# A weight ring of twelve units, a norm's factors spread by TensorE, and two query units loaded in the head

## The diff under test

The ring has twelve slots. The room for them comes from `ln_par`, which is gone, and from buffers that now share their place (`v_row`, `oT`, `pick`, `picked`). The factors of the first norm of block a are loaded in the place of the queries; those of its second norm are laid over the keys by TensorE from `ln_par_b`, a quarter of the columns at a time, in the groups 28, 32, 36 and 40, and copied by ScalarE two groups later. All eight expert query units are loaded before the keys, and two of the four query units of layer 1 behind k/v. The other two and the output product's four wait for the landing of v row 157 of 160 (counted from 0) instead of the last dot of layer 0.

```diff
--- before.py
+++ after.py
@@ -63,7 +63,7 @@
 
 
 UNIT = 2048
-RING = 10
+RING = 12
 XT_PARTS = 4
 U_F, U_Q, U_I, U_G, U_O0, U_PQ0, U_KV, U_WQ, U_O1, U_PQ1, N_UNITS = np.cumsum(
     [0, 4, 4, 4, 4, 4, 8, 2, 4, 4, 8]).tolist()
@@ -100,6 +100,8 @@
 QUERY_STEPS = {2: 0, 4: 1, 8: 4, 11: 5, 17: 6, 21: 7}
 SCORE_STEPS = {7: 0, 14: 2, 24: 3}
 COPY_BEHIND = 2
+
+LN_STEPS = {28: 0, 32: 1, 36: 2, 40: 3}
 
 
 def gates_of(u, h1):
@@ -154,7 +156,7 @@
 
         W = overlaid("ring", [("raw", [P, RING, UNIT], F32)], [("lo", [P, RING, UNIT], F32R)])
         ring = W.raw
-        ln_par, ln_par_b = sb("ln_par", [P, 2, D]), sb("ln_par_b", [P, 2, QUART])
+        ln_par_b = sb("ln_par_b", [P, 2, QUART])
         h_a, h_b = sb("h_a", [P, D]), sb("h_b", [P, QUART])
         ident, iota = sb("ident", [P, P]), sb("iota", [P, WIN])
         fold = sb("fold", [P, OWN])
@@ -174,11 +176,10 @@
             "main",
 
             [("xT_t", [P, DC, SEQ], F32), ("fT", [P, HEADS, SEQ], F32), [[("kT", [P, HEADS, SEQ], F32)], [("sq", [P, D], F32)]],
-             [[("decT", [P, HEADS, SEQ], F32)], [("o_row", [P, 2, D], F32)]], ("qT", [P, HEADS, WIN], F32), ("gT", [P, HEADS, WIN], F32),
-             ("v_row", [P, 2, D], F32),
+             [[("decT", [P, HEADS, SEQ], F32)], [("o_row", [P, 2, D], F32)]], [[("qT", [P, HEADS, WIN], F32)], [("oT", [P, HEADS, WIN], F32)]], ("gT", [P, HEADS, WIN], F32),
 
              [[("w_hi", [P, HI_RING, UNIT], F32R), ("xT_hi", [P, DC, SEQ], F32R), ("xT_lo", [P, DC, SEQ], F32R)],
-              [("kl_row", [P, 2, D], F32), ("state", [P, 5, D], F32), ("oT", [P, HEADS, WIN], F32),
+              [("v_row", [P, 2, D], F32), ("kl_row", [P, 2, D], F32), ("state", [P, 5, D], F32),
                ("att", [P, HEADS, WIN], F32)]],
              ("o_rms", [P, 2, HEADS], F32),
              ("past", [P, HEADS], F32), ("first", [P, SEQ], F32), ("tmp", [P, SEQ], F32),
@@ -188,15 +189,14 @@
              ("ang", [P, 2, HALF], F32), ("rnd", [P, 2, HALF], F32), ("red", [P, 2, HALF], F32),
              ("ones", [P, P], F32)],
 
-            [("hT", [P, DC, WIN], F32), ("keys_t", [P, NHC, NKEYS], F32), ("u_rows", [P, ROWS, D], F32),
+            [("hT", [P, DC, WIN], F32), [[("keys_t", [P, NHC, NKEYS], F32)], [("ln_1", [P, 2, D], F32)]], ("u_rows", [P, ROWS, D], F32),
              [[("v_rows", [P, ROWS, D], F32)],
-              [("kT2", [P, KVH, WIN], F32), ("logit", [P, KVH, WIN], F32), ("prob", [P, KVH, WIN], F32)]], ("sc", [P, 5, 4, NKEYS], F32), ("cut", [P, 4, NKEYS], F32),
+              [("kT2", [P, KVH, WIN], F32), ("logit", [P, KVH, WIN], F32), ("prob", [P, KVH, WIN], F32)]], ("sc", [P, 5, 4, NKEYS], F32), [[("cut", [P, 4, NKEYS], F32)], [("picked", [P, SLOTS, TOPK], F32)]],
              ("val", [P, 4, TOPK], F32), ("ix_u", [P, 4, TOPK], U32), ("ix", [P, 4, TOPK], F32),
-             [[("cand", [P, 2, TOPK * TOPK], F32)], [("pT_b", [P, KVH, P], F32)]],
+             [[("cand", [P, 2, TOPK * TOPK], F32)], [("pT_b", [P, KVH, P], F32)], [("pick", [P, SLOTS, TOPK], F32)]],
              [[("cand_cut", [P, 2, TOPK * TOPK], F32)], [("aoT", [P, DC, OWN], F32)]],
              ("top_s", [P, 2, TOPK], F32), ("top_j", [P, 2, TOPK], U32), ("j_int", [P, 2, SLOTS], U32),
-             ("j_f", [P, 2, SLOTS], F32), ("pick", [P, SLOTS, TOPK], F32), ("picked", [P, SLOTS, TOPK], F32),
-             ("key_sel", [P, 2, SLOTS], F32), ("gate", [P, UNITS, SLOTS], F32), ("gsum", [P, 2], F32),
+             ("j_f", [P, 2, SLOTS], F32), ("key_sel", [P, 2, SLOTS], F32), ("gate", [P, UNITS, SLOTS], F32), ("gsum", [P, 2], F32),
              ("expert", [P, UNITS, SLOTS], I32), ("dot", [P, UNITS, SLOTS], F32),
              ("gelu", [P, UNITS, SLOTS], F32), ("weight", [P, ROWS, P], F32), ("kv_a", [P, 2 * KV], F32),
              ("rt", [P, 4, KVH, HALF], F32), ("rmax", [P, KVH], F32), ("nmax", [P, KVH], F32),
@@ -204,7 +204,7 @@
         )
 
         C = overlaid(
-            "queries", [("q_t", [P, NHC, WIN], F32)],
+            "queries", [("q_t", [P, NHC, WIN], F32)], [("ln_0", [P, 2, D], F32)],
             [[[("kv_b", [P, 2 * KV], F32)], [("q1_t", [P, NHC, OWN], F32)]],
              ("kv_sum", [P, 2 * KV], F32), ("q_row", [P, QUART], F32),
              ("q4T", [P, KVH, GRP, OWN], F32), ("pT_a", [P, KVH, P], F32), ("q1_row", [P, 512], F32)])
@@ -244,6 +244,7 @@
         h_turned, hT_ready, hA_ready, h_spread = (
             sem("h_turned"), sem("hT_ready"), sem("hA_ready"), sem("h_spread"))
         q_copied, sc_ready, sc_copied = sem("q_copied"), sem("sc_ready"), sem("sc_copied")
+        ln_spread, ln_copied = sem("ln_spread"), sem("ln_copied")
         mixed_a, q1st_done, q1st_copied, sc1st_ready, sc1st_copied = (
             sem("mixed_a"), sem("q1st_done"), sem("q1st_copied"), sem("sc1st_ready"), sem("sc1st_copied"))
         gate_in, gate_exp, expert_ready = sem("gate_in"), sem("gate_exp"), sem("expert_ready")
@@ -288,9 +289,9 @@
                     sp.wait_ge(unit_done, u - RING + 1)
                 sp.dma_start(ring[:, u % RING, :], stream[u]).then_inc(w_in[u % RING], 16)
 
-            def load_ln(k):
+            def load_ln():
                 for a in range(2):
-                    sp.dma_start(ln_par[:, a, :], ln[k, a:a + 1, :].rearrange("a d -> (a d)")
+                    sp.dma_start(C.ln_0[:, a, :], ln[0, a:a + 1, :].rearrange("a d -> (a d)")
                                  .partition_broadcast(P)).then_inc(par_in, 16)
 
             def load_ln_b(k):
@@ -305,26 +306,27 @@
             sp.dma_start(ring[:, 0, UNIT // 2:], stream[0][:, UNIT // 2:]).then_inc(w_in[0], 16)
             for u in range(1, U_O0):
                 load(u)
-            load_ln(0)
+            load_ln()
             load_ln_b(0)
             for u in range(U_O0, U_PQ0):
                 load(u)
 
-            for u in range(U_PQ0, U_PQ0 + 6):
+            for u in range(U_PQ0, U_KV):
                 load(u)
             sp.wait_ge(o_ready, HEADS // 2)
             sp.dma_start(B.keys_t[:], keys[0]).then_inc(keys_in, 16)
-            for u in range(U_PQ0 + 6, U_WQ):
+            for u in range(U_KV, U_WQ + 2):
                 load(u)
 
             sp.wait_ge(row_ready, 2)
-            load_ln(1)
             load_ln_b(1)
 
             sp.wait_ge(unit_done, U_KV)
 
-            sp.wait_ge(dots, 5 * SLOTS)
-            for u in range(U_WQ, U_O1 + 4):
+
+            last_but = 5 * SLOTS - 3
+            sp.wait_ge(v_in[last_but % ROWS], 16 * (last_but // ROWS + 1))
+            for u in range(U_WQ + 2, U_O1 + 4):
                 load(u)
             sp.wait_ge(row_ready, 4)
             load_ln_b(2)
@@ -748,6 +750,17 @@
                     add_row(u, k + i, acc_a)
 
 
+            def spread_ln(j):
+
+                if j == 0:
+                    pe.wait_ge(sc_copied, 4)
+                    pe.wait_ge(par_b_in, 16 * 2)
+                else:
+                    pe.wait_ge(ln_copied, j)
+                pe.matmul(ps[:, 5, :], pick_j[:, j, :], ln_par_b[:].rearrange("p a c -> p (a c)"), start=True,
+                          stop=True).then_inc(ln_spread, 1)
+
+
             queries(2)
             queries(3)
             scores(1)
@@ -759,6 +772,8 @@
                     scores(SCORE_STEPS[g])
                     if SCORE_STEPS[g] == 3:
                         spread_b(hps_b)
+                if g in LN_STEPS:
+                    spread_ln(LN_STEPS[g])
 
             pe.wait_ge(sc_copied, 4)
             for k in range(SLOTS):
@@ -1000,6 +1015,11 @@
                         copy_scores(n + 1, 4, n)
                     if n == 3:
                         copy_scores(4, 5, 4)
+                if g - COPY_BEHIND in LN_STEPS:
+                    j = LN_STEPS[g - COPY_BEHIND]
+                    act.wait_ge(ln_spread, j + 1)
+                    act.activation(B.ln_1[:, :, j * QUART:(j + 1) * QUART],
+                                   ps[:, 5, :].rearrange("p (a c) -> p a c", a=2), ACT.Copy).then_inc(ln_copied, 1)
                 u, i = divmod(g, NG)
                 if g == 1:
                     exp_gates(0, 1, 2)
@@ -1242,7 +1262,7 @@
                 own(dve.scalar_tensor_tensor(e, i, 1.5, e, ALU.add, ALU.mult))
                 dve.scalar_tensor_tensor(h[:], a, e, par[:, 1, :], ALU.mult, ALU.add).then_inc(row_ready, 1)
 
-            def norm_a(k, n_par, acc):
+            def norm_a(k, acc, par, par_set, n_par):
 
                 own(dve.scalar_tensor_tensor(acc, h_a[:], ALPHA, acc, ALU.mult, ALU.add))
                 for half in range(2):
@@ -1250,8 +1270,8 @@
                 own(last)
                 own(dve.bn_aggr(mean_var[:, 0, :], stats[:, 0].rearrange("p a b -> p (a b)")))
                 own(dve.tensor_scalar(var_eps[:, 0:1], mean_var[:, 0, 1:2], LN_EPS, None, ALU.add))
-                dve.wait_ge(par_in, 32 * n_par)
-                scale_rows(k, acc, h_a, 0, ln_par)
+                dve.wait_ge(par_set, n_par)
+                scale_rows(k, acc, h_a, 0, par)
 
             def norm_b(k, n, bank):
 
@@ -1271,7 +1291,7 @@
 
```

(4 more changed lines are left out.)

## The computation

```python
def _layernorm(x, g, b):
    mu = jnp.mean(x, -1, keepdims=True)
    var = jnp.mean(jnp.square(x - mu), -1, keepdims=True)
    return (x - mu) * lax.rsqrt(var + LN_EPS) * g + b

def _peer(h, w_pq, sub_keys, u_tab, v_tab):      # 8 heads, 16 experts each, of 128 * 128
    q = (xf @ w_pq).reshape(T, PEER_HEADS, 2, PEER_HALF)
    s = jnp.einsum('thcd,hckd->thck', q, sub_keys)
    s1, i1 = lax.top_k(s[:, :, 0], K)
    s2, i2 = lax.top_k(s[:, :, 1], K)
    cand = (s1[..., :, None] + s2[..., None, :]).reshape(T, PEER_HEADS, K * K)
    top_s, j = lax.top_k(cand, K)
    gate = jax.nn.softmax(top_s, axis=-1)
    a = jnp.einsum('td,thkd->thk', xb, u_tab[ib])
    w = gb * jax.nn.gelu(a, approximate=False)
    return jnp.einsum('thk,thkd->td', w, v_tab[ib])

def reference(x, positions, ...):                # D 1024, 256 tokens, all float32
    for l in range(2):
        # layer 0: HGRN2 (gated linear recurrence); layer 1: sliding-window attention with sinks
        mix = _hgrn2(h, ...) if l == 0 else _swa_sink(h, k_sh, v_sh, sw_w_q, sinks, sw_w_o, cos, sin)
        h = _layernorm(DN_ALPHA * h + mix, ln_mix_g[l], ln_mix_b[l])
        h = _layernorm(DN_ALPHA * h + _peer(h, ...), ln_ffn_g[l], ln_ffn_b[l])
        if l == 0:
            k_sh, v_sh = _shared_kv(h, w_kv, cos, sin)
    return h
```

## The kernel as it stood

| | |
|---|---|
| time, median of 3 | 875.93 us (874.87 to 877.67) |
| profiled execution, its own time | 867.05 us |
| its span, slowest core | 864.9 us (cores 848.7 to 864.9) |
| granted TensorE clock, mean of the cores | 0.808 to 0.827 of full speed |
| busy: PE / PEld / DVE / ACT / POOL | 66% / 36% / 58% / 12% / 43% |
| DMA | 257.20 MB, mean 297 GB/s; gathers 202.02 MB of them |
| chain that ended last, by engine | DMA 43%, PE 25%, DVE 15%, issue 9%, POOL 5% |

### Profiler output for the unedited kernel

How to read it: one execution, slowest core, us unless ns; L and a number is a source line. 1 busy time by engine, 2 the same in 40 slices (tenths; PEclk the granted TensorE clock), 3 DMA queues, 4 the chain that set the end, 5 groups by cost and what they waited for, 6 DMA issues and landing times.

```text
span 864.9 us, 8138 instructions; the slowest of 8 cores (848.7 to 864.9 us)
## 1 busy us (share of the span) xinstructions
PE 572.7 (66%) x2824; PEld 314.2 (36%) x2824; DVE 503.1 (58%) x1351; ACT 104.3 (12%) x224; POOL 370.6 (43%) x413
## 2 busy tenths in 40 slices
PE   7999999359769778766776766654235488504233
PEld 5988958226335444222222222221002156301000
DVE  2997537187665586447774487544654422557434
ACT  3332211030100010000100001000100122210000
POOL 2100001435646656555666556455564300256650
PEclk9999999669889989998889899899555679955555
DMA  8998337949999999999999999999999899799995
GB/s 289 332 337 288 113 115 253 321 120 313 321 304 288 329 323 334 330 312 316 324 325 318 327 326 323 317 337 328 329 296 331 271 352 318 230 361 298 326 330 193
DMA packets 65640, 257.20 MB, mean 297 GB/s; under 512 B 7312, under 2 KB 7456, under 8 KB 60608
## 3 DMA queue, kind: packets, MB, share of 16 engines
q0 software_dynamic: 55648, 202.02, 71.5%
q1 hardware_dynamic: 9952, 54.66, 18.5%
HBM read 256.52 MB, written 0.13 MB: 297 GB/s over the span
## 4 chain that ended last, share of the span: by engine, by line
DMA 43%; PE 25%; DVE 15%; issue 9%; POOL 5%; ACT 1%; another core or an unknown queue 1%; SPq 1%; POOLq 0%; DVEq 0%
DMA v_rows<-v_dram,expert 23%; DMA u_rows<-u_dram,expert 18%; PE ps L736 7%; PE ps L430 3%; POOL v_rows L385 3%; DVE u_rows L1378 3%; PE ps L443 3%; POOL u_rows L385 2%; PE ps L740 2%; DMA raw<-stream_dram 2%; DVE tmp L1109 2%; PE ps L501 1%; PE ps L685 1%; DVE lo L275 1%
## 5 line engine op out<-in xcount | busy, mean ns | idle before, releaser
L1378 DVE SCALAR_TENSOR_TENSOR u_rows<-u_rows,ps 128x1024 f32<-128x1024 f32 x192 | 232.4, 1220 | 217.7 <-DMA u_rows<-u_dram,expert 166.9
L736 PE MATMUL ps<-v_rows,weight 128*128 128x512 f32 x512 | 271.5, 680 | 122.7 <-DVE weight L1391 56.3
L385 POOL DMA_INDIRECT u_rows<-u_dram,expert x192 | 180.9, 942 | 221.1 <-DVE expert L1348 134.8
L385 POOL DMA_INDIRECT v_rows<-v_dram,expert x192 | 180.6, 941 | 185.3 <-PE ps L736 104.1
L736 PEld LDWEIGHTS ps<-v_rows,weight 128*128 128x128 f32 x512 | 104.7, 216 | 282.3 <-issue 183.7
L740 PE MATMUL ps<-v_rows,weight 128*32 128x256 f32 x512 | 63.3, 601 | 130.1 <-DVE weight L1391 46.8
L740 PEld LDWEIGHTS ps<-v_rows,weight 128*32 128x32 f32 x512 | 14.7, 139 | 177.9 <-DMA v_rows<-v_dram,expert 102.0
L976 ACT ACTIVATE gelu<-dot 128x2 f32<-128x2 f32 x96 | 19.4, 203 | 468.4 <-DVE u_rows L1378 344.1
L430 PE MATMUL ps<-xT_t,raw 128*128 128x160 f32 (+1 forms) x288 | 42.9, 309 | 0.0
L430 PEld LDWEIGHTS ps<-xT_t,raw 128*128 128x128 f32 x288 | 41.1, 190 | 1.2 <-issue 0.2
L1391 DVE TENSOR_SCALAR weight<-ident,gelu,gate 128x128 f32<-128x128 f32 x128 | 39.3, 357 | 0.0
(11 more groups left out here) (293 smaller groups left out, 600.8 us busy)
## 6 DMA issues: line engine op xcount, KB each, us to landing
raw<-stream_dram SPq DMA_DIRECT2D x45, 1024.0 KB, 18.3
u_rows<-u_dram,expert POOLq DMA_INDIRECT x192
v_rows<-v_dram,expert POOLq DMA_INDIRECT x192
ln_par<-ln_dram SPq DMA_DIRECT2D x4, 512.0 KB, 12.8
keys_t<-keys_dram SPq DMA_DIRECT2D x2, 1024.0 KB, 11.7
xT_t<-xT_dram SPq DMA_DIRECT2D x4, 256.0 KB, 7.1
raw<-stream_dram SPq DMA_DIRECT2D x2, 512.0 KB, 6.4
ln_par_b<-ln_b_dram SPq DMA_DIRECT2D x4, 256.0 KB, 15.3
```

The source lines that it names most:

```text
L385: pool.indirect_dma_start(to[:, n % ROWS, :], None, table, bass.IndirectOffsetOnAxis(ap=B.expert[:, u, k:k + 1], axis=0)).then_inc(arrived ...
L736: last = pe.matmul(acc[:, f], B.weight[:, n % ROWS, :], row[:, f], start=first, stop=end, skip_group_check=True)
L1378: dve.scalar_tensor_tensor(r, r, 1.0, h, ALU.mult, ALU.mult, accum_out=B.dot[:, u, k:k + 1]).then_inc(dots, 1)
```

## On the chip

The kernel now needs 0.62% less time.

The changed kernel took 871.08 us (median of 17 runs), the kernel before 875.93 us (17 runs). The ratio is 0.9938, 95% interval 0.9916 to 0.9961: about 5.4 us faster. The medians are over all runs, the ratio over the undisturbed ones. The profiled execution took 865.81 us, against 867.05 us before, 1.2 us less, so the pair of profiles shows less of the gain than the repeated runs do.

The account below looks back on a forecast made before the run. The prediction took the kernel to be bound by the gathered rows through both layers. Its sum was 875.9 - 3.5 = 872.4 us, the 3.5 from the last v rows and the head at nothing; it predicted 872.5 us, range 868 to 877.

Parts of the forecast that it names:

- faster: Whole kernel: faster by over 0.3%, chance 0.58; within 0.3% had 0.30, slower 0.12.
- one left at nothing: Head: two units move into stretches where the DMA engines are half idle; counted at nothing.
- The step that failed: Between the layers: six units take 18 us, the 8 MB before 24 us; query and output products get weights in time.
- The term that carried the sum: Handover from layer 0: last v rows have the queues to themselves, about 3.5 us off the path.
- the later start: Layer 1's query and output products: issuing six units later should not come back as a wait; last lands near 710.
- the factors' new way: Head: 1 MB of factors leaves; four small matmuls on TensorE and four copies on ScalarE cost nothing.
- the head's gap: Head, at 154.24: TensorE's 13.01 us gap, waiting for nothing shown, should stay.
- the 7 us that were feared: Head's gap, or one like it, could grow by some 7 us and eat the gain: 880 us; slower had 0.12.

## Looking back

### Why the prediction was right in its time and wrong in its reason

The prediction was 872.5 us, 3.4 us under the time before, in a range of 868 to 877, with faster as the likeliest. The time was 871.08 us and the ratio 0.9938 (0.9916 to 0.9961), about 5.4 us. Direction and range held. The reason given for it did not: that the sum came out near is luck, with a term that was too large beside one left at nothing.

**The main cause: 2.1 MB less to move between the layers.** Two of the sixteen weight units of 1 MB that stood between the last v row of layer 0 and the first gathers of layer 1 were loaded in the head, the part of the kernel ahead of layer 0's gathers. With the whole change except that these two were loaded between the layers again, the kernel took 1.0007 of the time before (0.9980 to 1.0034) instead of 0.9938, so the gain was gone. That kernel has the new wait, the deeper ring and the new factors, so none of the three makes the gain by itself. With the two in the head and only the new wait undone, it took 0.9957 (0.9919 to 0.9994). With the eight units, the early issue, the ring of ten and the new factors it took 0.9981 (0.9952 to 1.0011), and with 2.1 MB of unread weights put in beside them 1.0056 (1.0024 to 1.0087), 6.5 us more. From the last dot of layer 0 to the end, the mean over the cores was 173.7 us with six units between the layers, 178.7 with eight and 183.7 with ten. In pairs that differ in the 2.1 MB alone it was 5.8, 5.7 and 7.8 us. On core 3 the DMA engines are busy 97 to 101% of every stretch of 10 us up to 740, from 690 on before the change and from 700 on with it, so a megabyte taken out ends the stream sooner: the last weights landed 61.8 us after the last dot before the change, 57.6 with it, and 68.3 with the unread ones (means of the cores). The mean rate there, 329 GB/s before and 342 after, gives 6.1 to 6.4 us for 2.1 MB.

The Trainium skill, HBM Reference, Specifications (TRN2): with both cores of a pair streaming, a core gets about 358 GB/s; by that figure 2.1 MB would take 5.9 us, as an estimate. The trace agrees roughly: stretches of 10 us between the layers with the DMA engines at 97% or more moved 265 to 384 GB/s on core 3.

**Where the gain appears.** In part as a plain wait, in part behind it. Before the change TensorE waited 1.8 to 6.5 us for weights in layer 1's expert queries, mean 3.9; after it 0 to 3.5 us, mean 1.7. With all eight units between the layers and everything else changed it waited 4.7 us there, and with the unread ones 7.0. That two of the query product's own units are there early is not the gain by itself, as that product had waited 0.3 us before (mean). The last weights were read 2.8 us after layer 1's first gather was issued before the change, and 0.5 us ahead of it after (means). From the first gather to the end took 114.4 us instead of 116.9, and 113.2 with the new wait undone; that this is because the gathers then share the queues less fits the times, but no run shows it by itself.

**The step that failed.** The prediction asked whether the weights would come in time for the query and output products, on the chain of one core. It worked out that six units take 18 us to load and eight take 24, and then gave this difference no price: the two units counted only as a move into half idle stretches of the head, at nothing. It was right that they cost nothing there (the first gather of layer 0 was issued at 151.4 us before and 151.2 us after, mean of the cores), but left out what their absence saved at the other end, some 5 us. The expert queries, whose weights come last, do not stand in it at all.

**The term that carried the sum was mis-sized.** The prediction gave 3.5 us to the last v rows, which were to land without the weights beside them. On the core it was read from, they did: the last two rows came 1.26 and 1.28 us apart instead of 2.59 and 3.07. But that core was the extreme one, and even there the time from the last dot to the last v row's product fell by 2.4 us, from 9.7 to 7.4, and the row before these two came 2.37 us after its predecessor with no weights issued yet. From the last dot to the last v row's product the cores before had 4.9 to 9.7 us, mean 7.0; with the change 4.9 to 7.4, mean 5.8. Over all kernels measured, the five with the early issue have a mean of 6.1 us and the three with the late one 5.6 us: 0.5 us, not 3.5. Three pairs differ in the wait alone. Adding it to the kernel before took the ratio from 1 to 1.0020, adding it with the two units in the head from 0.9957 to 0.9938, and adding it with the new ring and factors but all eight units between the layers from 0.9993 to 1.0007: no effect that these runs can show. The Trainium skill, DMA: Bandwidth & Descriptors, Queues, rings and completion order: each DMA engine takes turns, packet by packet, among the queues that have work. The wider spacing of the last rows beside the weights, 2.59 and 3.07 us against 1.26 and 1.28, agrees with that on this core, though the 2.37 us without weights show that the rows can come as far apart without them.

**Right: the later start does not come back as a wait, with six units.** From block b's second norm to its third took 33.7 us instead of 34.0, and the query product waited for no weights. In the kernel before with that wait alone the start did come back: 36.7 us, the query product waited 1.7 us, and the kernel took 1.0020 of the time. With the new ring and factors and all eight units between the layers it was 36.0 us with the late issue and 35.7 with the early one. So the two parts are tied: without the units in the head the wait is at best neutral.

**Not contradicted: the factors' new way at nothing.** With it alone the kernel took 0.9981 (0.9952 to 1.0011). **Right: the head's gap stays, and does not grow by the 7 us that were feared.** This idle time of TensorE ahead of a score product was 13.0 us on core 3 and 9.3 on core 1, and is 6.3 and 10.8 us after; no run shows what sets it. **The ring's depth by itself** brought nothing that could be measured: with twelve slots, the new factors and all eight units between the layers, 0.9993 (0.9960 to 1.0025). It is needed as room for the two units.

What stays open: which share of the saved time comes from the shorter waits and which from the gathers behind them, and whether the late issue brings anything at all once only six units are left. The kernel with it had 0.9938, without it 0.9957, and the intervals overlap; the stage sums have it the other way (174.2 and 173.1 us).

### What to carry to other kernels

When DMA is busy without a break from one stage into the next, price a transfer by its bytes, also where one core's chain shows no wait for it: here 2.1 MB moved out of such a stretch into one with idle DMA engines made the stretch 5 to 6 us shorter, and 2.1 MB added made it 8 us longer. A wait that keeps transfers off the last critical ones can only pay if those that it delays have slack; check the sum of bytes behind it first. And read a term that is to carry the sum from all cores, not from the slowest one alone.

### What the runs showed that was not expected

The deeper ring let SyncE issue the last weights of layer 1 earlier by its semaphores, yet they went out no sooner. SyncE's waits for TensorE at that line fell from 12.1 to 4.1 us on core 3, in these lines of before and of after:

```profile
SPq L338 <- PE ps L630: 10.3, 4, 6.5
...
SPq L338 <- PE ps L790: 1.8, 1, 1.8
```

```profile
SPq L340 <- PE ps L632: 3.1, 1, 3.1
...
SPq L340 <- PE ps L805: 1.0, 1, 1.0
```

But the issue of eight loads took 24.05 us before and 23.93 us after, as single issues grew (median 644 ns before, 2070 ns after, the longest 6480 and 8230 ns), as the lines of before and after show:

```profile
L338 SPq DMA_DIRECT2D raw<-stream_dram x8: 367/644/6480, 706.0 to 729.7; - x8
```

```profile
L340 SPq DMA_DIRECT2D raw<-stream_dram x8: 368/2070/8230, 705.6 to 721.3; - x8
```

The issue of 8.23 us shows no semaphore that it waited for, so the issuing queue itself seems to have been held up; the runs do not show by what.

The same code ran at different paces: the changed kernel and its variants with the wait undone, with all eight units late, and with both, differ up to the last dot of layer 0 in two loads of the head at most. Their means from block b's first norm to that dot were 540.4, 535.1, 536.8 and 538.4 us. A difference of a few microseconds in one profile of that stage says nothing, which is why the pair of profiles showed 1.2 us where the repeated runs showed 5.4.
